# A 31-step threshold search split in two alternating groups of row tiles, with ScalarE's gate results moved ahead of its counts

**Profiler page.** One profiled execution on the slowest core, in us unless ns is written; L12 is line 12 of the kernel. 1 busy time (PEld: TensorE's weight loads), 2 busy tenths in 40 slices (PEclk: granted clock), 3 DMA queues, 4 the chain that ended last, 5 costly groups with the idle time before them and its releaser, 6 DMA issues. The chain is left out here.

```text
span 3065.5 us, 36622 instructions
## 1 busy us (share of the span) xinstructions
PE 2864.4 (93%) x14048; PEld 2378.8 (78%) x14048; DVE 1290.1 (42%) x2072; ACT 1040.1 (34%) x1863; POOL 1015.5 (33%) x688
## 2 busy tenths in 40 slices
PE   2989999999999999999998889879999999998998
PEld 2878888787788888878887667768878888887877
DVE  6646556422620000011746877564455232222143
ACT  3224544101520000012654666435443222212243
POOL 2001122424623333334642143420163333332454
PEclk9999999999999999999999999889999999999999
DMA  4631111322311111123430122100141111112242
GB/s 182 198 112 28 29 38 56 99 76 96 131 62 48 48 48 48 48 90 98 160 121 8 35 73 94 42 7 1 49 165 56 48 48 48 48 48 82 96 151 90
DMA packets 196094, 230.24 MB, mean 75 GB/s; under 512 B 11640, under 2 KB 140792, under 8 KB 195960
## 3 DMA queue, kind: packets, MB, share of 16 engines
q1 hardware_dynamic: 195960, 228.44, 23.2%
HBM read 203.24 MB, written 25.17 MB: 75 GB/s over the span
## 5 line engine op out<-in xcount | busy, mean ns | idle before, releaser
L133 PE MATMUL psum<-sb_h_hi,sb_w_hi 128*128 128x512 f32 x1792 | 707.2, 395 | 14.7 <-POOL sb_w_lo L928 9.6
L135 PE MATMUL psum<-sb_h_hi,sb_w_lo 128*128 128x512 f32 x1792 | 699.9, 391 | 0.0
L134 PE MATMUL psum<-sb_h_lo,sb_w_hi 128*128 128x512 f32 x1792 | 699.6, 390 | 0.0
L1567 POOL TENSOR_TENSOR sb_out_lo<-sb_out_raw,sb_out_hi 128x512 fp32r<-128x512 f32 (+1 forms) x176 | 314.2, 1791 | 468.0 <-ACT sb_out_hi L1554 467.8
L926 POOL TENSOR_SCALAR sb_w_hi<-sb_w_raw 128x1024 fp32r<-128x1024 f32 x99 | 105.4, 1065 | 905.2 <-PE psum L135 626.2
L133 PEld LDWEIGHTS psum<-sb_h_hi,sb_w_hi 128*128 128x128 f32 x1792 | 337.9, 189 | 86.8 <-POOL sb_w_lo L928 10.4
L135 PEld LDWEIGHTS psum<-sb_h_hi,sb_w_lo 128*128 128x128 f32 x1792 | 337.6, 188 | 71.2
L134 PEld LDWEIGHTS psum<-sb_h_lo,sb_w_hi 128*128 128x128 f32 x1792 | 337.9, 189 | 68.2
L133 PE MATMUL psum<-sb_out_hi,sb_a_hi 128*128 128x512 f32 x928 | 366.1, 395 | 10.4 <-DVE sb_a_lo L1559 9.5
L135 PE MATMUL psum<-sb_out_hi,sb_a_lo 128*128 128x512 f32 x928 | 363.0, 391 | 0.0
L134 PE MATMUL psum<-sb_out_lo,sb_a_hi 128*128 128x512 f32 x928 | 362.9, 391 | 0.0
(11 more groups left out here) (419 smaller groups left out, 4344.8 us busy)
## 6 DMA issues: line engine op xcount, KB each, us to landing
sb_w_raw<-in_w_up SPq DMA_DIRECT2D x44, 512.0 KB, 3.8
sb_late_w<-in_w_ada SPq DMA_DIRECT2D x32, 512.0 KB, 4.7
sb_w_raw<-in_w_in SPq DMA_DIRECT2D x54, 256.0 KB, 3.1
sb_w_raw<-in_w_ffn_gate SPq DMA_DIRECT2D x22, 512.0 KB, 3.8
sb_w_raw<-in_w_ffn_up SPq DMA_DIRECT2D x22, 512.0 KB, 3.8
sb_out_raw<-in_w_ffn_down SPq DMA_DIRECT2D x44, 256.0 KB, 3.0
sb_out_raw<-in_w_down SPq DMA_DIRECT2D x44, 256.0 KB, 2.8
sb_out_raw<-in_w_ffn_down SPq DMA_DIRECT2D x21, 512.0 KB, 3.5
```

The source lines that it names most:

```text
L133: nc.tensor.matmul(out, stationary.hi, moving.hi, start=start, stop=False)
L134: nc.tensor.matmul(out, stationary.hi, moving.lo, start=False, stop=False)
L135: return nc.tensor.matmul(out, stationary.lo, moving.hi, start=False, stop=stop)
L1567: self.nc.gpsimd.tensor_tensor(w.lo, raw, w.hi.bitcast(F32), ALU.subtract).then_inc(self.w_lo, 1)
```

**Starting point.**

| what | us |
|---|---|
| median of three runs | 3076.17 |
| lowest and highest | 3072.93, 3076.42 |
| the profiled execution | 3067.32 |
| span of its trace | 3065.5 |
| PE busy in it | 2864.4 (93%) |
| DVE, ACT, POOL busy | 1290.1, 1040.1, 1015.5 |
| search, first to last mask | 1726.6 to 1966.3 |

**Reference program.**

```python
proj = hn @ w_in[l]
rq, rk, rv, rg, aq, ak, av, iq, ik, iw = split_columns(proj)
ret_out = retention(rope(rq), rope(rk), rv, rg)      # o * rsqrt(mean(o*o)) * silu(gate)
...
iscore = jnp.where(causal[None], iscore, -jnp.inf)   # per block of 128 queries
_, sel = lax.top_k(iscore, k_sel)                    # k_sel = 256
...
p = jax.nn.softmax(logits, axis=-1)                  # over the selected keys
```

**Patch.** The six row tiles form two groups, LONG (the three longest) and SHORT (the three shortest). In each step DVE compares LONG, decides SHORT of the step before, compares SHORT, does the rotary embedding or the gating, and decides LONG of this step. ACT's fourth count, that of the longest tile of SHORT, is now the last of the four. On ACT the first turned keys of the gate chunk are copied out at the end of V, ahead of the second half of the weights' high parts, and the gate of the last G item is written ahead of that item's counts. PE begins the A chunk with two K-tiles of its first item before it asks for the bank of the second, and does one more K-tile of both before it turns to the retention's last outputs. One transposition moves from k == 5 to k == 7.

```diff
-SUMMED = tuple(range(NP_ - 4, NP_))
+SUMMED = (NP_ - 3, NP_ - 2, NP_ - 1, NP_ - 4)
+LONG, SHORT = range(NP_ - 3, NP_), range(NP_ - 3)
...
-    def decide(self, dve, chain, n):
+    def decide(self, dve, chain, n, group):
-        dve.wait_ge(self.counted, (n + 1) * len(SUMMED))
+        dve.wait_ge(self.counted, n * len(SUMMED) + (len(LONG) if group is LONG else len(SUMMED)))
...
-                        if k == 5:
+                        if k == (7 if t == 2 else 5):
                             turn_parts(t - 2)
...
-                    if c == Q_ or t > 1:
+                    if c == Q_ or t > 1 or (c, t) == (A_, 0):
                         bank_free(n)
...
                     elif c == A_:
+                        if t == 0:
+                            steps(n, 0, 2)
+                            bank_free(n + 1)
+                            steps(n + 1, 0, 2)
+                            pair(n, 2, 3)
                         if t < 3:
                             turn_free((G_, TB - 3 + t))
                             ret.turn_outputs(pe, TB - 3 + t).then_inc(turned, 1)
                         if t == 0:
                             ret.outputs(pe, TB - 1)
-                        if t == 0:
-                            pair(n, 0, KD)
+                            pair(n, 3, KD)
...
-                        top.compare(dve, chain, s)
+                        top.compare(dve, chain, s, LONG)
+                        if s:
+                            top.decide(dve, chain, s - 1, SHORT)
+                        top.compare(dve, chain, s, SHORT)
                         if at == 0:
                             beside(n)
-                        top.decide(dve, chain, s)
+                        top.decide(dve, chain, s, LONG)
+                        if s == BITS - 1:
+                            top.decide(dve, chain, s, SHORT)
...
                     if c == G_:
-                        turn_done((K_, t))
-                        ret.keys_out().then_inc(turn_out, 1)
+                        if t:
+                            turn_done((K_, t))
+                            ret.keys_out().then_inc(turn_out, 1)
...
                     if t == TB - 1 and c + 1 < 5:
                         highs(c + 1, 0, 4)
+                    if (c, t) == (G_, TB - 1):
+                        gates(n)
                     for s in range(STEPS[n], STEPS[n + 1]):
                         top.count(act, s)
-                    if t == TB - 1 and c + 1 < 5:
-                        highs(c + 1, 4, KD)
                     if c == V_:
                         product(act, n)
...
+                    if (c, t) == (V_, TB - 1):
+                        turn_done((K_, 0))
+                        ret.keys_out().then_inc(turn_out, 1)
+                    if t == TB - 1 and c + 1 < 5:
+                        highs(c + 1, 4, KD)
+                    if c == G_ and t < TB - 1:
+                        gates(n)
```

More of the change, by code:

```diff
@@ L2349, in compared, with compare @@
         return mask_of(self.tops, j) if n < TOP_STEPS else self.rows(j)
-    def compare(self, dve, chain, n):
-        nc, at = self.nc, self.value(self.cand)
-        if n == 0:
+    def compare(self, dve, chain, n, group):
+        nc, at, cols = self.nc, self.value(self.cand), slice(group.start, group.stop)
+        if n == 0 and group is LONG:
             dve.wait_ge(self.cut, NP_)
         for j in SUMMED:
-            nc.vector.tensor_scalar(mask_of(self.masks, j), self.compared(j, n), at[:, j:j + 1], None, ALU.is_ge).then_inc(self.masked, 1)
-        for j in range(NP_):
+            if j in group:
+                nc.vector.tensor_scalar(mask_of(self.masks, j), self.compared(j, n), at[:, j:j + 1], None, ALU.is_ge).then_inc(self.masked, 1)
+        for j in group:
             if j not in SUMMED:
@@ L2362, in compare @@
         if n < BITS - 1:
-            chain.note(nc.vector.tensor_scalar(self.later[:, :], self.cand[:, :], 1 << (BITS - 2 - n), None, ALU.bitwise_or))
+            chain.note(nc.vector.tensor_scalar(self.later[:, cols], self.cand[:, cols], 1 << (BITS - 2 - n), None, ALU.bitwise_or))
     def count(self, act, n):
@@ L2372, in count @@
                                       accum_out=self.cnt[:, j:j + 1]).then_inc(self.counted, 1)
-    def decide(self, dve, chain, n):
-        nc = self.nc
+    def decide(self, dve, chain, n, group):
+        nc, cols = self.nc, slice(group.start, group.stop)
         dve.wait_ge(chain.sem, chain.base + chain.k)
-        dve.wait_ge(self.counted, (n + 1) * len(SUMMED))
-        chain(nc.vector.tensor_tensor(self.fell[:, :], self.cnt[:, :], self.need[:, :], ALU.is_lt))
-        chain(nc.vector.scalar_tensor_tensor(self.cand[:, :], self.fell[:, :], BITS - 1 - n, (self.later if n < BITS - 1 else self.cand)[:, :],
+        dve.wait_ge(self.counted, n * len(SUMMED) + (len(LONG) if group is LONG else len(SUMMED)))
+        chain(nc.vector.tensor_tensor(self.fell[:, cols], self.cnt[:, cols], self.need[:, cols], ALU.is_lt))
+        chain(nc.vector.scalar_tensor_tensor(self.cand[:, cols], self.fell[:, cols], BITS - 1 - n, (self.later if n < BITS - 1 else self.cand)[:, cols],
                                              ALU.logical_shift_left, ALU.bitwise_xor))
@@ L3088, in parts_out, with gates @@
                     nc.scalar.activation(q_tiles[t][:, :, :], src, ACT.Copy).then_inc(q_out, 1)
+                def gates(n):
+                    t = items[n][1]
+                    product(act, n)
+                    if t >= 3:
+                        act.wait_ge(turned, place[G_, t - 3] + 1)
+                    nc.scalar.activation(ret.gr[t % 3][:, :], core.ps[:, n % 3, :], ACT.Silu).then_inc(act_read, 1)
                 highs(0, 2, KD)
```

**Outcome.** The kernel needs nearly the same time, 0.39% less.

The changed kernel takes 3062.3 us (median of 6 runs, 3058.66 to 3063.7) against 3072.45 us for the kernel before (6 runs, 3067.89 to 3076.42). The two medians differ by 10.15 us. The ratio taken over the runs is 0.9961, with a 95% interval of 0.9951 to 0.9971: faster by 9 to 15 us. The prediction had 3060 us and a range of 3051 to 3070 us.

What follows compares the result with a forecast made beforehand. PE was taken to bound this stretch, losing three waits at chunk starts (before V, G's first scores and A). Gains of 5 + 2 + 9 = 16 us on PE's own path gave 3060 us, range 3051 to 3070.

Steps and rivals of the forecast that it cites:

- The start of A: Before chunk A: PE no longer waits for ACT's last gate, going on at 1964.4 us instead of 1973.05; net 9 us.
- 3 us of clock back: At chunk A: without the wait for the gate PE's clock stays up, worth another 3 us or so.
- new wait for the decayed scores: At chunk A: last counts come some 3 us later, so PE waits about 2 us for scores the last outputs need.
- The search before V: Steps before V: two groups save 0.5 to 0.7 us per step, with the earlier first decision perhaps 5 of 8.3 us.
- The split's own three small operations: DVE's search step: three more tiny operations of 0.17 us, mostly filling DVE's wait.
- the strongest way to the other side: Split DVE steps, some 0.6 us longer, become the bound; PE waits longer at V, A held back: about 3084 us; slower 0.04.
- The start of G: Before G's first scores: copying turned keys ahead of four weight copies takes about 2 of the 2.7 us wait.

**Why the prediction's time was right, and which of its terms were wrong.**

**The main cause.** The kernel became faster because PE no longer stands 8.62 us before chunk A, the attention's queries, where it waited for ACT's last gate. With the reordering at the ends of V and G and at the start of A alone, the search undivided, the kernel took 3061.89 us, the time of the whole change within the intervals (ratios 0.9966 and 0.9961). With the divided search alone it took 3073.0 us, a ratio of 1.0004 (0.9995 to 1.0014).

**The start of A: right, and larger.** The prediction put the gate's result ahead of ACT's counts at 9 us: 8.62 us of waiting off, 3 us of clock back, 2 us lost to a new wait for the decayed scores. Measured are 12.3 us. The waiting fell from 8.62 to 1.16 us, and the clock gave 4.8 us, not 3: before, the same matmuls took 20.27 us at a mean granted clock of 0.73, having stood still for 8.62 us, and after it 15.46 us at 1.00. The new wait for the decayed scores didn't come: PE turned to the retention's last outputs at 1974.07 us, after some 4.5 us of matmuls that need only weights, and no wait stands there in the timeline. 1.16 us of waiting for low parts of weights on GpSimd came instead.

**The search before V: the step that failed.** The prediction read a step of the search in chunk K, the keys, as bound by ACT's four counts and the decision in turns, had the split take 0.5 to 0.7 us off each step, and let the wait before V fall by 5 of its 8.3 us. The step grew from 5.69 to 6.28 us, the wait to 10.74 us, and V began 5.7 us later. Of these 5.7 us about 3.1 are longer waits of PE between the starts of Q and V (16.4 us in all before, 19.5 after), and about 2.2 are its clock (96.89 us busy before, 99.10 after, for the same work).

ACT was not last: DVE's decision was held by GpSimd's rotary addition. The addition starts when DVE's rotary products are done and runs 1.28 us, and DVE's comparison of the counts, which reads two operands from SBUF, ends only with it. Before the change the comparison had first waited 0.75 us for ACT's counts, so that it began 0.6 us after the addition, and took 0.70 us instead of 0.17; after the change it begins with the addition and takes 1.23 us. So the time that the earlier counts won was spent beside the addition. The split's own three small operations, which the prediction let vanish in DVE's wait, take 0.19 to 0.20 us each from start to start (1802.54 to 1803.13 us), and they lengthened DVE's loop by the 0.59 us measured. The 0.70 us was in the rows that the prediction rested on. The same operation takes 0.17 us in chunk V of the trace before, where GpSimd is idle:

```profile
1848.26 0.17 DVE L2379 TENSOR_TENSOR sb_fell<-sb_cnt,sb_need 128x6 int32<-128x6 f32 x1 [1.30 <-ACT sb_masks L2371]
```

A duration four times that was read as work.

Two runs show it. With the addition left out, and nothing else changed, the decision took 0.17 us and the step 5.21 us. With the rotary embedding moved ahead of two compares that also count, and all operations kept, the addition ran beside those compares without lengthening them, the decision took 0.16 us, the step 5.30 us, and the kernel 3054.28 us (ratio 0.9938, 0.9921 to 0.9954).

The Trainium skill, on its page "SBUF — State Buffer", section "Who interferes with whom", states that a DVE instruction with two SBUF inputs contends with a GpSimd instruction that reads SBUF, because its second input comes through a read port that the two engines share, and that the form of tensor_scalar which writes out its accumulator does not enter the modes that take the shared pair. The traces of the changed kernel and of the one with the embedding moved agree: 1.23 us for the comparison beside the addition, and 0.61 and 0.74 us for the two counting compares, as without it. That the port is the means is the page's statement; the runs show who held whom, not by which path.

The prediction had named, as the strongest way to the other side, DVE steps that grow by some 0.6 us, become the bound and let PE stand longer at V. In K that came about, at 0.59 us. The rest of that way, a later A and 3084 us, did not.

**The start of G: right in direction, the size and the reason off.** The prediction gave 2 of the 2.7 us that PE waits for the first turned keys, by copying them before four weight parts. From V to the end of G the changed kernel is 6.6 us faster. Of that, 3.5 us are waits: the 2.70 us are gone and so is one of 0.82 us for the decayed scores. The other 3.1 us are clock, which the term did not have: PE was busy 123.09 us there before and 119.97 after, and the granted clock in the 10.6 us behind the 2.70 us wait was 0.84, where after the change it stays at 1.00; in the first 10.3 us of V it was 0.72 before and 0.83 after.

The divided search alone gives 6.7 us there, with the copy in its old place. In V there is no rotary addition, and a step fell from 5.33 to 4.65 us; that the two waits vanish because DVE's and ACT's results then come sooner is inferred, no run takes the steps of V apart from the others. The copy's new place alone gives 2.5 us: the 2.70 us are gone, but with the undivided search PE waits 1.93 us more for decayed scores that DVE makes late. So the split did pay, in the chunk where GpSimd was idle, and about as much as it cost in the two chunks before.

**The sum.** Forecast were 5 + 2 + 9 = 16 us. Measured are -5.7 + 6.6 + 12.3 = 13.2 us by the time that the first probabilities are turned, and about 10 us by the last feed-forward part. The 3 us between lie in the output projection, where PE's waits are the same, but the granted clock over 35 us was 0.91 after and 1.00 before:

```profile
2281.00:2316.00 35.00, 32.72 (x160) 27.02 (x160) 27.34 (x30) 17.22 (x37) 19.05 (x21) 1.00 0.15 46
```

for the kernel before, and after the change:

```profile
2273.00:2308.00 35.00, 32.72 (x148) 26.71 (x148) 24.70 (x28) 15.77 (x33) 16.28 (x17) 0.91 0.14 42
```

In the same 35 us PE did 148 and not 160 matmuls. The kernel with the divided search alone has 0.91 there as well, and the changed kernel without the rotary addition has 1.00. These are single executions, and what decides it was not found.

That 3062.3 us came so close to the forecast 3060 is in good part luck. A gain that was missed (11 us too much hoped for before V) was mostly made up by two that were underrated (3 us at A, 5 us in G). And the forecast took its 16 us off the 3076.17 us known then, while the kernel before took 3072.45 us beside the changed one: the gain itself was 10.15 us, not 16.

**What to carry to other kernels.**

A short operation that takes several times as long in one place as in another may be held there and not working: look for what ends when it ends, here GpSimd's addition, before the engine named as releaser. Where such a hold ends the loop, giving another engine's result earlier bought nothing (K's step went from 5.69 to 6.28 us); putting DVE work that doesn't meet GpSimd's instruction beside it did (5.30 us), and cost only an order. A wait of several us on PE can cost more than its length when the clock falls with it: here 4.8 us beside the 8.62.

**What the runs showed of the hardware that was not expected.**

GpSimd's splitting of weights holds DVE's masks as well as its small operations. At the end of K, beside four splits of 1.3 us each, DVE's three masks of LONG (the three longest row tiles) took 4.16 us in the changed kernel, against 1.18 us one step before:

```profile
1820.28 1.18 DVE L2359 TENSOR_SCALAR sb_masks<-sb_tops,sb_cand 128x768 bf16<-128x768 bf16 x3
...
1826.25 5.19 POOL L3036 TENSOR_TENSOR sb_w_lo<-sb_w_raw,sb_w_hi 128x512 fp32r<-128x512 f32 x4
...
1827.57 4.16 DVE L2359 TENSOR_SCALAR sb_masks<-sb_tops,sb_cand 128x768 bf16<-128x768 bf16 x3
```

The kernel before has it too, right ahead of the 8.31 us wait before V:

```profile
1816.25 5.14 POOL L3025 TENSOR_TENSOR sb_w_lo<-sb_w_raw,sb_w_hi 128x512 fp32r<-128x512 f32 x4
...
1816.35 1.20 DVE L2380 SCALAR_TENSOR_TENSOR sb_cand<-sb_fell,sb_later 128x6 int32<-128x6 int32 x1
...
1817.59 4.45 DVE L2357 TENSOR_SCALAR sb_masks<-sb_tops,sb_cand 128x640 bf16<-128x640 bf16 x4
```

In the steps before, these two take 0.17 and 1.47 us. So about 4 us of DVE's time went there (1.03 + 2.98), an estimate of the part of that wait which the search's alternation of counts and decisions did not cause. Where the rotary addition is hidden or left out, DVE's operations beside the splits lose 4.2 us in the same way, and the wait before V is still 4.94 and 5.74 us. What a step without the splits would bring there was not tried.
